# Two gather rings of seven and twelve slots in place of eight and eight, and a descriptor scratch of 4 KB in place of 16

### What does this kernel compute?

```python
h = h + concatenate([y_a, y_b, y_c]) @ w_out
# peer_ffn, for u = rmsnorm(h)
idx, g = top 16 of the product keys of each of 8 heads, softmax of their scores
ue = take(expert_u, idx, axis=0)          # (tokens, 128, 1024)
ve = take(expert_v, idx, axis=0)
act = gelu(einsum("td,ted->te", u, ue)) * g
out = einsum("te,ted->td", act, ve)
# after it
h = h + sigmoid(rmsnorm(h) @ w_gate) * (p @ w_proj)
```

### Which lines change?

GpSimd's descriptor scratch, which lies in SBUF, is asked for with 4,096 bytes of each partition in place of the default 16,384. V's ring gets four slots of 4 KB more, U's one less. The slot numbers at which the rings grow must be multiples of the ring's length (and of four for V), so they go from 720 to 721 and from 680 to 684. In the later phase U has 13 slots (14 before) and V 16 (12 before).

```diff
-RU, RV, Q = 8, 8, 4
+RU, RV, Q = 7, 12, 4
...
-GROW_U, GROW_V = 720, 680
+GROW_U, GROW_V = 721, 684
...
-    nc = bacc.Bacc("TRN2", target_bir_lowering=False, num_devices=1)
+    nc = bacc.Bacc("TRN2", target_bir_lowering=False, num_devices=1, dynamic_dma_scratch_size=4096)
```

### What did one profiled run look like?

The page is one execution under the profiler, slowest core; times in us unless marked ns, Lnnn a source line. Parts: engine busy times, 40 slices in busy tenths (PEclk is TensorE's granted clock), DMA queues, the critical chain, the costliest instruction groups (busy, mean ns, idle before and its releaser), DMA issues.

```text
span 3496.5 us, 33958 instructions
## 1 busy us (share of the span) xinstructions
PE 2415.9 (69%) x10840; PEld 1175.3 (34%) x10840; DVE 2212.4 (63%) x5390; ACT 823.0 (24%) x2011; POOL 1958.6 (56%) x2064
## 2 busy tenths in 40 slices
PE   8999597877778687656878776756835554555436
PEld 4754255433333454322333444322311111111101
DVE  1344967666556777675566777675556766676640
ACT  2442333231232233221122233231111111111100
POOL 0001555555555666565555656665667767676763
PEclk9999798779889877868988876878967666677768
DMA  6437999989999999999999999999999999999996
GB/s 208 151 110 253 375 389 382 339 337 375 413 410 410 410 397 378 392 389 411 412 405 411 409 386 378 391 406 412 411 409 409 409 409 409 409 409 409 409 396 239
DMA packets 367063, 1299.64 MB, mean 372 GB/s; under 512 B 52376, under 2 KB 75168, under 8 KB 347304
## 3 DMA queue, kind: packets, MB, share of 16 engines
q0 software_dynamic: 294912, 1073.87, 77.8%
q1 hardware_dynamic: 71976, 223.61, 16.7%
HBM read 1275.62 MB, written 25.25 MB: 372 GB/s over the span
## 4 chain that ended last, share of the span: by engine, by line
DMA 36%; PE 29%; POOL 13%; DVE 10%; issue 8%; ACT 3%; SPq 1%; DVEq 0%; POOLq 0%; ACTq 0%
DMA v_ring<-peer_v,idx_v 21%; DMA u_ring<-peer_u,idx_u 10%; PE ps L2189 8%; POOL v_ring L982 6%; PE ps L1927 6%; POOL u_ring L968 5%; DVE u_ring L1734 4%; PE ps L2111 3%; DMA front<-peer_u,idx_u 3%; PE ps L2122 3%; PE ps L2046 2%; PE ps L2014 1%; DMA front<-peer_v,idx_v 1%; PE ps L2220 1%; POOL front L968 1%
## 5 line engine op out<-in xcount | busy, mean ns | idle before, releaser
L1734 DVE CUSTOM_DVE_ANT_0 u_ring<-u_ring,ps 128x1024 f32<-128x1024 f32 x892 | 1074.2, 1218 | 501.8 <-DMA u_ring<-peer_u,idx_u 494.5
L982 POOL DMA_INDIRECT v_ring<-peer_v,idx_v x908 | 866.9, 955 | 775.0 <-PE ps L2189 534.2
L968 POOL DMA_INDIRECT u_ring<-peer_u,idx_u x892 | 851.9, 955 | 631.3 <-DVE idx_u L1709 315.4
L2189 PE MATMUL ps<-v_ring,spread 128*32 128x512 f32 x3632 | 642.3, 842 | 657.5 <-DMA v_ring<-peer_v,idx_v 656.7
L2189 PEld LDWEIGHTS ps<-v_ring,spread 128*32 128x32 f32 x3632 | 129.6, 136 | 984.3 <-issue 982.5
L1927 PE MATMUL ps<-front 128*128 128x512 f32 x1024 | 457.6, 602 | 3.9 <-DMA front<-weight_blocks 2.7
L1927 PEld LDWEIGHTS ps<-front 128*128 128x128 f32 x1024 | 193.5, 193 | 266.6 <-issue 262.8
L2122 PE MATMUL ps<-front 128*128 128x512 f32 x512 | 225.5, 596 | 0.4 <-DVE front L1640 0.4
L1734 DVE CUSTOM_DVE_ANT_0 front<-front,ps 128x1024 f32<-128x1024 f32 x132 | 160.4, 1220 | 94.7 <-DMA front<-peer_u,idx_u 93.7
L2189 PE MATMUL ps<-front,spread 128*32 128x512 f32 x464 | 93.7, 950 | 150.3 <-DMA front<-peer_v,idx_v 150.3
L2046 PE MATMUL ps<-front 128*128 128x256 f32 x768 | 185.0, 395 | 0.6 <-DVE a_max L1498 0.6
(11 more groups left out here) (261 smaller groups left out, 3026.1 us busy)
## 6 DMA issues: line engine op xcount, KB each, us to landing
front<-weight_blocks SPq DMA_DIRECT2D x140, 1024.0 KB, 8.0
v_ring<-peer_v,idx_v POOLq DMA_INDIRECT x908, 12.0
u_ring<-peer_u,idx_u POOLq DMA_INDIRECT x892, 12.2
front<-x SPq DMA_DIRECT2D x16, 512.0 KB, 7.5
scores<-front SPq DMA_DIRECT2D x32, 256.0 KB, 9.3
s_in<-scores SPq DMA_DIRECT2D x64, 128.0 KB, 9.2
front<-c_bias_all SPq DMA_DIRECT2D x32, 192.0 KB, 6.0
front<-cs_rows SPq DMA_DIRECT2D x6, 1024.0 KB, 8.5
```

The costliest lines, as they stand in the source:

```text
L968: nc.gpsimd.indirect_dma_start(row, None, io["peer_u"][0], bass.IndirectOffsetOnAxis(ap=k.idx_u[:, t % 2, j:j + 1], axis=0)).then_inc(here ...
L982: nc.gpsimd.indirect_dma_start(row, None, io["peer_v"][0], bass.IndirectOffsetOnAxis(ap=k.idx_v[:, m % 2, column:column + 1], axis=0)).the ...
L1734: nc.vector.tensor_tensor_reduce(out=row, in0=row, in1=k.un_ps, scale=1.0, scalar=0.0, op0=ALU.mult, op1=ALU.add, accum_out=k.dots[:, t % ...
L2189: last = mm(k.acc_ps[32 * j:32 * j + 32, half * 512:(half + 1) * 512], centres[:, at:at + 32], row[:, half * 512:(half + 1) * 512], start= ...
```

### How fast was the old version?

| | |
|---|---|
| median time | 3498.49 us |
| profiled execution, its own time | 3498.18 us |
| its span | 3496.5 us |
| TensorE busy | 2415.9 us (69%) |
| VectorE busy | 2212.4 us (63%) |
| GpSimd busy | 1958.6 us (56%) |
| ScalarE busy | 823.0 us (24%) |
| gathers' queue (q0) | 1073.87 MB in 294,912 packets, 77.8% of 16 engines |
| read from HBM in all | 1275.62 MB |
| V gathers, U gathers: issue to landing, median | 12.0 us, 12.2 us |

### What was expected?

Transfers at 409 GB/s were taken as the bound from about 2,300 us, with an 89 us shortfall before it; winning back 35 us of that gave 3,463 us, between 3,425 and 3,508.

### What happened to the run time?

Run time stayed within half a per cent, down by 0.39%.

The kernel after took 3482.27 us (median of five runs, 3479.3 to 3486.88) beside 3498.49 us before: a ratio of 0.9961, 95% interval 0.9943 to 0.9978. That is 16 us (0.5%) faster by the medians and 0.4% by the ratio. The kernel before was run five times for this ratio, with the same median (3487.76 to 3501.74). The profiled execution after, the fastest of its five, took 3479.3 us with a span of 3477.5 us, 19.0 us less than the span before, so what is read from the two traces explains some 3 us more than the medians differ by.

A forecast was written before the change was run, and what follows sets the result against it.

The forecast's parts named there:

- the transfers, at 409 GB/s, are the floor: From about 2,300 us on, transfers set the pace at a flat 409 GB/s, which no ring can raise.
- the 89 us: Transfers' shortfall against 409 GB/s, fifth to twenty-seventh slice, where front work crowds the slots: all that deeper rings can win.
- 35 of the 89 us: The part of the transfers' shortfall before about 2,300 us that the prediction counted on winning back.
- will grow: GpSimd's 182 short waits for U slots, 0.5 us on average, lengthen with U's ring one slot shorter; no size given.
- V's slots would loosen a loop: VectorE's front steps stand behind its dots and TensorE waits for those steps; twelve V slots loosen this by one quad.
- V's rows are not late: In 610 to 875 us TensorE waited hardly at all for V rows, 5.1 us.
- four more pairs bridge about 10 us of a burst: Each gather pair takes about 2.6 us of transfer, so four more cover many bursts; the longest wait is 18.3 us.
- the smaller scratch moves nothing: In GpSimd's descriptor scratch: a gather stays at about 955 ns and the few rows in flight should fit.
- The ways to the slower side: GpSimd short of descriptor space, or seven U slots starving VectorE in top-k bursts: 40 us lost, 3,538 us; slower 0.14.

### Why was the prediction right in its direction and wrong in its size?

**The main cause of the outcome.** The kernel became 16 us faster (ratio 0.9961, interval 0.9943 to 0.9978) because V's ring went from eight to twelve slots, and no faster than that because U's ring lost a slot in the same change. Beside eight U slots the four V slots are worth 29 us (3496.26 us with eight and eight, 3467.38 us with eight and twelve, the latter with the norm's gain row left out to make room); taking U from eight to seven beside twelve of V gives 13 us back (3467.38 against 3480.74 us, both without the gain row; with it, seven and twelve took 3482.27 us). 29 less 13 is 16. The two do not simply add up: beside seven U slots the four V slots are worth 20 us (3502.19 us with seven and eight, 3482.27 us with seven and twelve).

**That the transfers, at 409 GB/s, are the floor, and that what rings can win is the 89 us by which they fall short of it before about 2,300 us: nothing contradicts it.** The flat stretches stayed at 409 GB/s. The shortfall and the span of the profiled executions fell together: by 21 and 19 us in the kernel after (67.6 us are left), by 33 and 33.5 us with eight U and twelve V slots (56 us are left). That deeper rings could win all of it is not shown.

**That 35 of the 89 us would come back: this is the term that was mis-sized.** It measured 16 us. The 35 was meant as what is left after U's shorter ring; but the sentence that U's short waits "will grow" gave this growth no number, and it took 13 us. The V slots alone brought 29 us, less than the net that was forecast. GpSimd's wait for U slots had been 99.6 us, 0.5 us at a time, and that looked like little to lose. It was small because GpSimd stood waiting for V slots in the same bursts: with eight U slots they were 94.2 us beside eight V slots and 485.8 us beside twelve; the lost U slot then added only 72 us (557.9 us with seven and twelve; both kernels with twelve V slots leave out the gain row). In the change itself V's waits fell from 534.2 to 67.1 us and U's rose from 99.6 to 547.9 us, up to 14.9 us at a time. A wait of one ring was hidden under the wait of the other, since one engine issues both in turn. The totals of these waits do not give the time: 666 us before, 634 us after, and 642 us in the kernel with eight and twelve slots, which was the fastest.

**That V's slots would loosen a loop, which began with VectorE waiting for U rows behind GpSimd's waits for V slots: not borne out in the kernel after, and in part with eight U slots.** In 610 to 875 us VectorE waited 34.1 us for U rows before and 33.6 us after, and over the whole span 588 us before (494.5 and 93.7) and 590 us after (484.7 and 105.0). With twelve V slots and U left at eight it was 11.7 us and 554 us. So the V slots did loosen the loop where U kept its eight slots; the lost U slot tightened it again. That V's rows are not late was read from the same stretch, where TensorE waited 5.1 us for them; in 875 to 1,225 us of the kernel before it waited 71.8 us.

**That four more pairs bridge about 10 us of a burst: right for V's wait, and of no use in the deepest hollow.** GpSimd's longest wait for a V slot, 18.27 us in the kernel before, became 5.63 us in the same burst after. But VectorE stands still in such a burst too, so no dot frees a U slot however many V slots there are: in the burst that follows it waited 11.23 us for ScalarE, and GpSimd stood 14.94 us for a U slot. The stretch of front work between two steps of VectorE, 15.55 us long, was 15.55 us in the kernels with eight and eight, seven and twelve, and eight and twelve slots, and the transfers in 612 to 787 us moved 338, 334 and 337 GB/s. This hollow, 30 us of the 89, was won neither by V's slots nor by U's: there, by these traces, the front work sets the pace. One part of it stands out in the trace: TensorE was idle for 8.08 us before the block that all others waited for, most likely until its weights had landed. Neither loading them earlier nor much deeper rings were tried.

**That the smaller scratch moves nothing: right, and shown.** With it alone the kernel took 3496.26 us, ratio 0.9999 (0.9988 to 1.0010), and GpSimd waited 534.0 us for V slots as before (534.2). A gather was 955 ns of GpSimd before and 957 to 960 ns in the kernel after. The Trainium skill, in "SBUF — State Buffer", section "SBUF size: 192, 224, or 256?", counts 16 KiB of each partition as taken by the descriptor scratch; the kernel after takes 4 KB of it and uses the other 12 KB for three slots.

**The ways to the slower side, 40 us lost by too little descriptor space or by seven U slots starving VectorE: the first did not show, the second was there, but smaller.** With U alone cut to seven and V left at eight the kernel took 3502.19 us, ratio 1.0016 (1.0005 to 1.0028), about 6 us slower than with eight and eight (5 us against the kernel before on the same chip). Beside twelve V slots the cut cost 13 us. That the three slots could as well have gone to U is not so: with eleven and eight it took 3494.52 us, ratio 0.9992 (0.9981 to 1.0002).

### What carries over to other kernels?

When one in-order engine fills two rings in turn, its waits show mainly the ring that is tighter. A small wait for the other is not slack, because it is hidden in the same bursts: here it went from 94 to 486 us when only the other ring was deepened. So price the shortening of the second ring as if the first had no waits left, and do not read the price from the waits' total; here one slot cost about 6 us beside the short ring and 13 us beside the deep one (a difference just at the edge of the noise). Deepening the tighter ring paid 29 us, deepening the other one nothing clear of zero. And before you count on a burst being bridged, look in the timeline at whether the consumer of the other ring stands still in it too, and at what the block that holds everyone is itself waiting for.

### What did the runs show of the hardware?

A quarter of the descriptor scratch served 1,024 U and 1,024 V gathers without a loss that shows (with both rings at eight, ratio 0.9999, 0.9988 to 1.0010). It also served 19 ring slots, and 29 later on, though no run compares the two sizes of scratch there; how small it may be made was not tried.

With more V rows in flight, V's median time from issue to landing rose from 12.0 to 17.6 us. In 875 to 1,225 us it rose from 11.9 to 18.2 us, with 411 GB/s moved in both kernels: where the transfers were saturated, the added rows took longer to land and brought no more bytes.

In both kernels, with one core at work, the flat stretch from 2,625 to 3,000 us moved 409 GB/s, nearly all of it gathers' rows (146.8 and 147.5 MB of 153.3). The Trainium skill, in "DMA: Bandwidth & Descriptors", section "Where 436 GB/s comes from", gives 435 GB/s as the ceiling of the ports and about 358 as the HBM limit of one core, which is 716 GB/s of a stack halved over two cores, and says that the HBM side binds for transfers between HBM and SBUF. The trace agrees with the first and, for one core working alone, not with the second: it stayed under 435 and well above 358. The measurement decides; no run here has two cores at work.
